# Issuing the writes that initialise the expert output buffer earlier: between the gate squares and the sample attention's writes

### Which function is being tuned?

```python
mod = silu(c) @ ada_w + ada_b                      # ada_w 2048 x 12288
q, k, v, u = split((LN0(x) * (1 + scale1) + shift1) @ w_in)
attn = window_attention(q, k, v, ...)              # prompt and sample groups
ssm = z * sigmoid(z @ ssm_glu_w + ssm_glu_b)       # z = gelu(s5(u))
o = concat([rms(attn) * g_attn, rms(ssm) * g_ssm]) @ w_out
x = LN1(alpha * x + gate1 * o)
h2 = LN0(x) * (1 + scale2) + shift2
# 32 experts of 2048 x 512 (gate, up) and 512 x 2048 (down), 12.6 MB each, top 2 per token
x = LN2(alpha * x + gate2 * hier_moe(h2))
```

### What was edited?

The 20 writes leave `moe_pool`, together with the wait for the last `w_out` chunk ahead of them. They now stand in GpSimd's program right after the eight gate squares and ahead of the wait for the sample attention (`so_ready`), with no wait of their own. All that GpSimd issues behind that place follows them in its program and on its queue.

```diff
         def moe_pool(pool):
-            n = first[("out", 3, 1)]
-            pool.wait_ge(landed[n % PRE_RING], 16 * (n // PRE_RING + 1))
-            for r in range(0, NBLK * SLOTS, P):
-                pool.dma_start(y_dram[r:r + P, :].rearrange("p (i n) -> p i n", i=4), spread_mid(con[:, 0:512], 4))\
-                    .then_inc(S("y_written"), 16)
             def body(e):
...
                     nc.gpsimd.tensor_tensor(gate[:, m, :], gate[:, m, :], gate[:, m, :], ALU.mult)\
                       .then_inc(S("sq_ready"), 1)
 
+                for r in range(0, NBLK * SLOTS, P):
+                    pool.dma_start(y_dram[r:r + P, :].rearrange("p (i n) -> p i n", i=4), spread_mid(con[:, 0:512], 4))\
+                        .then_inc(S("y_written"), 16)
                 pool.wait_ge(S("so_ready"), 4)
                 for g in range(NKV):
                     for r in range(REP):
                         pool.dma_start(attn_dram.rearrange("(b t) (h d) -> h t b d", b=NB, h=NH)[REP * g + r],
                                        OS[32 * g + 4 * r:32 * g + 4 * r + 4, :, :]).then_inc(S("so_out"), 16)
                 pool.wait_ge(S("so_out"), 256)
                 pool.dma_start(att[0:NS, 2, :], attn_dram).then_inc(S("so_in"), 16)
```

### Where does the old version spend its time?

How to read it: one execution, slowest core, us unless ns; L and a number is a source line. 1 busy time by engine, 2 the same in 40 slices (tenths; PEclk the granted TensorE clock), 3 DMA queues, 4 the chain that set the end, 5 groups by cost and what they waited for, 6 DMA issues and landing times.

```text
span 1579.3 us, 24380 instructions
## 1 busy us (share of the span) xinstructions
PE 1462.3 (93%) x9306; PEld 608.0 (38%) x9307; DVE 504.4 (32%) x1438; ACT 241.3 (15%) x620; POOL 135.0 (9%) x220
## 2 busy tenths in 40 slices
PE   4899999999998999899999899999999999999985
PEld 2457555566444455222323222323233232323222
DVE  8648344212343447611112112112121121211216
ACT  3221241043223323010100000000000000000011
POOL 4000000231300230000000000000000000000011
PEclk9999999999999997999999999999999999999998
DMA  9995888983588699999999789999979999999985
GB/s 325 384 386 182 301 321 334 315 226 107 176 312 315 243 371 409 424 421 422 421 421 421 306 345 423 421 422 421 421 317 420 420 421 421 422 421 422 421 353 212
DMA packets 119981, 562.53 MB, mean 356 GB/s; under 512 B 15793, under 2 KB 20689, under 8 KB 65481
## 3 DMA queue, kind: packets, MB, share of 16 engines
q1 hardware_dynamic: 100800, 510.20, 80.7%
q0 software_dynamic: 18640, 48.81, 9.0%
q10 hardware_dynamic: 482, 2.70, 0.5%
HBM read 568.93 MB, written 41.87 MB: 387 GB/s over the span
## 4 chain that ended last, share of the span: by engine, by line
PE 78%; DMA 14%; DVE 4%; ACT 2%; issue 2%; SPq 0%; POOL 0%; DVEq 0%; ACTq 0%; POOLq 0%
PE bank L835 24%; PE bank L853 12%; DMA ring<-in_exp_w_up 10%; PE bank L2468 6%; PE bank L792 6%; PE bank L2365 5%; PE bank L2215 4%; PE bank L355 3%; DMA ring<-in_w_in 2%; PE bank L2409 2%; DMA ring<-in_ada_w 2%; PE bank L844 1%; DVE BC L625 1%; PE bank L2297 1%; PE bank L2480 1%
## 5 line engine op out<-in xcount | busy, mean ns | idle before, releaser
L835 PE MATMUL bank<-ring,BC 128*64 128x512 f32 x1984 | 466.0, 603 | 14.4 <-issue 8.7
L835 PEld LDWEIGHTS bank<-ring,BC 128*64 128x64 f32 x1984 | 144.2, 138 | 327.1 <-issue 305.1
L853 PE MATMUL bank<-ring,BC 128*64 128x512 f32 x992 | 229.9, 618 | 16.7 <-ACT BC L735 16.1
L625 DVE TENSOR_TENSOR BC<-BC,bank 64x512 f32<-64x512 f32 x30 | 20.7, 691 | 538.3 <-ACT BC L733 538.3
L853 PEld LDWEIGHTS bank<-ring,BC 128*64 128x64 f32 x992 | 73.4, 141 | 150.1 <-issue 150.1
L792 PE MATMUL bank<-H,MOD 128*32 128x512 f32 (+1 forms) x1024 | 119.3, 585 | 0.6 <-DVE H L2075 0.6
L2468 PE MATMUL bank<-ring,MT 128*128 128x512 f32 x224 | 101.2, 600 | 0.3 <-ACT BC L1442 0.3
L560 POOL DMA_INDIRECT y_dram<-BC,y_row x30 | 28.9, 964 | 821.1 <-DVE y_row L634 709.0
L733 ACT ACTIVATE BC<-bank 64x512 f32<-64x512 f32 x30 | 17.6, 588 | 527.3 <-PE bank L835 527.3
L2365 PE MATMUL bank<-ring,MT 128*128 128x512 f32 x192 | 85.4, 598 | 0.0
L2215 PE MATMUL bank<-MT,ring 128*128 128x288 f32 x256 | 65.7, 419 | 6.3 <-DMA ring<-in_w_in 4.0
(11 more groups left out here) (564 smaller groups left out, 1330.3 us busy)
## 6 DMA issues: line engine op xcount, KB each, us to landing
ring<-in_exp_w_gate SPq DMA_DIRECT2D x128, 1024.0 KB
ring<-in_exp_w_up SPq DMA_DIRECT2D x128, 1024.0 KB
ring<-in_exp_w_down SPq DMA_DIRECT2D x128, 1024.0 KB
ring<-in_ada_w SPq DMA_DIRECT2D x96, 1024.0 KB
ring<-in_w_in SPq DMA_DIRECT2D x20, 1024.0 KB
y_dram<-con POOLq DMA_DIRECT2D x20, 1024.0 KB, 35.5
ring<-in_w_out SPq DMA_DIRECT2D x16, 1024.0 KB
ring<-in_ssm_glu_w SPq DMA_DIRECT2D x4, 1024.0 KB
```

Source lines behind the costliest of these rows:

```text
L625: V.tensor_tensor(AC[hi, :], SG[hi, :], bank[hi, 2, :], ALU.mult).then_inc(S("act_ready"), 1)
L835: mm = pe.matmul(bank[64 * i:64 * i + 64, 2, :], xT[:, k, :], ring[:, at, 512 * (k % 4):512 * (k % 4) + 512], start=(k == 0), stop=(k == K ...
L853: mm = pe.matmul(bank[64 * (c % 2):64 * (c % 2) + 64, 4 + c // 2, :], aT[:, j, :], ring[:, at, 512 * c:512 * c + 512], start=(j == 0), sto ...
```

### How long did it take before?

| | |
|---|---|
| time, median of 3 (lowest to highest) | 1584.21 us (1580.69 to 1585.96) |
| span of the profiled execution | 1579.3 us |
| TensorE matmul busy | 1462.3 us (93%) |
| DMA q1 (SyncE's loads) | 510.20 MB, 80.7% of 16 engines |
| DMA q0 (GpSimd's queue) | 48.81 MB, 9.0% of 16 engines |
| chain that ended last | PE 78%, DMA 14% (10% are the `ring<-in_exp_w_up` loads) |
| `y_dram<-con`, L554 | 20 DMAs of 1024.0 KB, median 35.5 us from issue to landing |
| all DMAs on `y_dram` | 84.0 us the longest from issue to landing |

### Did it help?

About level: a run takes 0.48% more time than it did.

The change made the kernel slower: 1590.69 us median of 15 runs (1583.76 to 1592.93) against 1583.78 us median of 15 runs of the kernel before (1579.89 to 1585.96), a ratio of 1.0048 with a 95% interval of [1.0035, 1.0060]. The profiled execution has a span of 1588.2 us (1579.3 before). Lines of the code behind the moved writes have numbers two to five lower than before.

A forecast was written before the change was run, and what follows sets the result against it. The prediction took DMA as the limit where the writes act. A gain of 8 us at the experts and 3 us of waits sum to -5 us: 1579 us, range 1569 to 1591, chance of faster 0.52.

The forecast's parts named there:

- 12 MB fit in, the other 9 MB compete, 3 us of waits: Writes moved to 379 us: about 12 MB fit until 415 us, 9 MB compete with loads; TensorE waits 3 us for w_out/ada_w.
- Half the rate for each queue: After 415 us, the other 9 MB and the loads each get half the rate; the writes are done near 455 us.
- Six chunks of lead: The loads that compete with the other 9 MB want 336 GB/s and hold only six chunks of lead.
- the larger lead at the experts gains 8 us: Traffic leaves 553 to 640 us; expert 0's last chunks land about 8 us sooner, covering TensorE's losses from 761 to 869 us.
- The way to the other side that I had named, 1592 us: Six-chunk lead used up by 440 us, TensorE waits 12 us or so, experts give only 4 us back; slower's chance 0.21.
- the delay of the sample attention's writes costs nothing: Behind the 21 MB on their queue, they land near 455 instead of 422 us; first wanted after 480 us, no cost.

### Why was the prediction wrong?

**The main cause of the slowdown is the `w_out` loads that come late.** I had forecast 1579 us, a gain of 5 us as the sum of 8 us won at the experts and 3 us lost to waits for chunks. Measured were 1590.7 against 1583.8 us, ratio 1.0048 [1.0035, 1.0060], inside the stated range but on the other side. In the middle of the output projection (425 to 486 us before) a stretch of 60.9 us became 5.7 us longer in one trace and 6.6 in another: TensorE waits 4.1 to 4.4 us for two `w_out` chunks and runs one group of 16 matmuls next to these waits in part at half its clock (8.62 and 8.83 us instead of 7.13 us). Between a second trace of each kernel, 6.6 of 6.8 us lie in this stretch. With half of the writes moved (no difference in time) and with all moved but 28 us earlier, it was 60.95 and 60.94 us as before, without a wait. That earlier place was slower for a reason of its own, a wait of 9.9 us for GpSimd, but behind this wait its one trace was as short as those of the kernel before (1201.9 us to the end; before 1200.9 and 1205.7 us, with the change 1211.8 and 1212.7 us).

**Step "12 MB fit in, the other 9 MB compete, 3 us of waits": right in kind, its size too small.** 10.5 MB did fit, in at 410 us: with ten writes moved there was no wait and no difference in time (1.0007 [0.9994, 1.0019]). Half the rate for each queue was right as well, and the end, forecast for 455 us, came near 465 us. DMA was full from 380 to 471 us at 379 to 413 GB/s. The queues of the change between 410 and 460 us, packets, MB, share of 16 engines:

```profile
q1 hardware_dynamic: 2563, 10.59, 51.5%
q0 software_dynamic: 2647, 10.14, 50.6%
```

The same window of the kernel before:

```profile
q1 hardware_dynamic: 3142, 13.83, 74.5%
q0 software_dynamic: 880, 0.81, 7.5%
```

GpSimd's queue (q0) took one half, and SyncE's loads (q1) moved 10.6 MB where they had moved 13.8. Six chunks of lead did not cover that, and the term that was too small is the waiting: 3 us forecast, 5.7 and 6.6 us measured with the slow matmuls. The Trainium skill ("DMA: Bandwidth & Descriptors", section "Queues, rings and completion order") says that each DMA engine goes round the queues that have work for it, a packet at a time. The shares of 51.5% and 50.6% agree with that. The half-speed clock next to the waits was missing from my sum: 1.5 and 1.7 us of it in the two traces.

**Step "the larger lead at the experts gains 8 us": the one that failed.** I took the last loads of expert 0 to land 8 us sooner and the whole gain to be kept until the DMA rate dips near 869 us. The landing was sized well: counted from the packets of SyncE's queue, expert 0's chunks are all in at 653.6 us in the kernel before, 10.5 us after the loop's first matmul, and with half of the writes moved at 645.3 us, 8.3 us sooner, 1.1 us after it. But the lead is capped. The loop's first matmul group with the change, then SyncE's first load for expert 1, then the stretch between them, in which the loads had all landed:

```profile
655.04 6.63 PE L830 MATMUL bank<-ring,BC 128*64 128x512 f32 x16 [2.62 <-issue]
```

```profile
662.00 0.35 SPq L399 DMA_DIRECT2D ring<-in_exp_w_gate  x1
```

```profile
655.00:660.00 5.00, 4.96 (x12) 1.50 (x14) 4.29 (x21) 1.59 (x3) 0.58 (x1) 0.50 0.01 3
```

At 3 GB/s DMA has nothing to do: all 12 chunks of the ring are filled, and expert 1's first load needs a slot that TensorE gives back only after its first use. What sets the end of the kernel is when expert 1's loads begin to move: from there to the end the eight traces of this case all take 924.2 to 926.4 us (where DMA makes no pause, counted from the landing of expert 0's last chunk). That moment came 10.5 us after the loop's first matmul before, 7.9 us after it with the change and 6.7 us after it with half of the writes moved. So 2.6 us of the 8 us could be kept here, and some 4 us at most.

The down projections show the same. From there the loads last one block longer than before: the first block longer than 27.7 us, clock stretches aside, is the sixth to seventh (30.06 us), where it was the fifth to sixth (29.94 us). The first nine down projections span 233.4 us instead of 236.2 us, one stretch of half-speed clock of 1.7 us taken out, a gain of 2.8 us, a third of the forecast.

**And even these 2.8 us are not the change's own.** With the writes issued at both places, nothing taken away, the same nine spanned 233.3 us and the time was 1590.4 us, as with the change. In a second trace of the kernel before, whose first down projection came at 674.5 instead of 665.3 us with no edit, they spanned 233.4 us. A loop that starts late finds more of its chunks there. In the traces the gain is seen only where the loop starts early: with half the writes moved the first down projection came at 666.6 us, the nine spanned 232.9 us (again with 1.7 us of half-speed clock taken out), and the span was 1577.3 against 1579.3 us. But that kernel's median was not below the one before (ratio 1.0007 [0.9994, 1.0019]), so a gain of 3 us is not there in the time. Why it is missing stays open; its mean clock was 0.969 against 0.971.

**The way to the other side that I had named, 1592 us: near in time by luck.** It had the lead of six chunks used up by 440 us, which is when the first wait ends (439.6 us), but 12 us of waits and a gain of 4 us. Measured were 4.1 to 4.4 us of waits, 1.5 to 1.7 us of slow matmuls and little or no gain.

**Step "the delay of the sample attention's writes costs nothing": right.** They had landed by 471.2 instead of 427.9 us, and the row that GpSimd writes next went out at 489.7 instead of 486.0 us, later by the 3.7 us that TensorE's work was late there. The transposes that read the sample attention wait for ScalarE in both kernels, 1.55 us.

**The clock.** The first trace of the change loses 4.7 us between 490 and 538 us and 4.9 us in the routing against the first trace before, at 1.2 instead of 2.4 GHz (granted clock 0.50), and gets 4.3 us back in the 30 blocks. The second trace of the old code has the same ones (48.66 and 47.19 us where the change has 48.81 and 47.31), so one trace of each cannot settle it. The Trainium skill ("TensorE: Matmul & The Clock Gate", Part 1) says of the slow matmuls at a kernel's start that their number differs from run to run of one kernel. The two traces of the same code differ in that way further on, with 17 and 27 us at half speed in the routing. What stays open: the mean granted clock over the change's 15 runs is 0.968, over 21 runs of the kernel before 0.971, over another ten of it 0.973, over ten with half of the writes moved 0.969 and over ten with TensorE merely delayed by 2.1 us 0.972. The slow matmuls next to the waits make up a part of it; whether the long slow stretches also come more often with the change is not shown. The 27 us in the routing stand in all four traces in which 20 writes were issued at an earlier place, and in one of the four others.

### What carries over to other kernels?

Moving bulk traffic into a quiet stretch pays only up to what the stretch holds, here 33 us at 379 GB/s; what spills over competes with the loads behind it, and a prefetch of six chunks, which sufficed while the loads had DMA nearly to themselves, does not suffice beside a second queue that takes half of it for 50 us. A gain from clearing the way for a prefetch is capped by the ring: once all slots are full, DMA idles, and more freed time is worth nothing. Here expert 1's loads could not begin before TensorE had used the first chunk of expert 0. Before a step of a few us is ascribed to a change, take a second trace of each kernel, as the clock alone made two traces of the same code differ by 4.6 us.

### What was not expected of the hardware?

GpSimd issues these 1 MB writes in 14.8 us for 20 and does nothing else meanwhile: placed ahead of small copies that TensorE needs, they cost 9.9 us of waiting, more than the 5.7 to 7.9 us that their traffic cost TensorE at the place of the change (three traces). An 8 KB write behind the 21 MB on the same queue took 51.3 us to land, against 2.2 us with the queue empty. And the waits for `w_out` do not each bring slow matmuls: in the two traces of the change the groups behind waits of 1.0 and 2.2 us took 7.1 us, those behind 1.9 and 3.4 us 8.6 and 8.8 us. The kernel before has a gap of 3.0 us at 508 us (for ScalarE's exponentials) with no drop behind it in its first trace and with one in its second.
